# A two-layer mixer and expert trunk: the residual transposed instead of the normed rows, the RMS scale applied at the evictions

**Trace summary.** How to read it: one execution, slowest core, us unless ns; L and a number is a source line. 1 busy time by engine, 2 the same in 40 slices (tenths; PEclk the granted TensorE clock), 3 DMA queues, 4 the chain that set the end, 5 groups by cost and what they waited for, 6 DMA issues and landing times.

```text
span 1516.7 us, 20259 instructions
## 1 busy us (share of the span) xinstructions
PE 1458.7 (96%) x7582; PEld 1228.7 (81%) x7582; DVE 1181.4 (78%) x1018; ACT 989.1 (65%) x955; POOL 10.1 (1%) x21
## 2 busy tenths in 40 slices
PE   6998999998997999999999999999999999999996
PEld 5887999988885888888888878888888887887884
DVE  4777544446865788888898798888889879888886
ACT  5665543336675577677767677767767767776774
POOL 1100000000000000000000000000000000000000
PEclk9999999999998899999999999999999999999998
DMA  9543555364423699899999989999999999999992
GB/s 352 178 145 106 168 193 182 110 188 167 140 84 125 231 376 362 321 365 367 333 346 362 371 307 377 371 314 371 364 321 346 369 348 335 369 367 320 364 375 82
DMA packets 213398, 427.44 MB, mean 282 GB/s; under 512 B 8080, under 2 KB 14240, under 8 KB 213344
## 3 DMA queue, kind: packets, MB, share of 16 engines
q1 hardware_dynamic: 212144, 422.46, 78.5%
q0 software_dynamic: 1200, 4.25, 0.7%
HBM read 424.58 MB, written 2.10 MB: 281 GB/s over the span
## 4 chain that ended last, share of the span: by engine, by line
PE 84%; DVE 8%; ACT 4%; issue 3%; DMA 1%; DVEq 0%; SPq 0%; ACTq 0%
PE ps L1289 81%; ACT w_hi L461 2%; PE ps L1624 2%; DVE x L816 1%; DVE hT_lo L816 1%; DVE w_lo L813 1%; DVE w_lo L808 1%; DMA stage<-w_in_dram 1%; DVE xn L816 0%; PE ps L1306 0%; ACT xn L473 0%; ACT hT_hi L485 0%; ACT w_hi L457 0%; DVE xdt L813 0%; DVE raw L813 0%
## 5 line engine op out<-in xcount | busy, mean ns | idle before, releaser
L813 DVE TENSOR_TENSOR w_lo<-stage,w_hi 128x2048 fp32r<-128x2048 f32 x336 | 764.7, 2289 | 121.8 <-ACT w_hi L461 121.1
L461 ACT ACTIVATE w_hi<-stage 128x2048 fp32r<-128x2048 f32 x336 | 644.9, 1923 | 210.5 <-PE ps L1289 210.5
L1289 PE MATMUL ps<-w_hi,hT_hi 128*128 128x512 f32 (+1 forms) x1088 | 430.1, 395 | 5.7 <-DVE hT_lo L813 3.8
L1289 PE MATMUL ps<-w_hi,hT_lo 128*128 128x512 f32 (+1 forms) x1088 | 422.3, 388 | 0.0
L1289 PE MATMUL ps<-w_lo,hT_hi 128*128 128x512 f32 (+1 forms) x1088 | 421.8, 388 | 0.0
L808 DVE TENSOR_TENSOR w_lo<-stage,w_hi 128x2048 fp32r<-128x2048 f32 (+4 forms) x73 | 148.9, 2044 | 132.9 <-ACT w_hi L457 132.7
L1289 PEld LDWEIGHTS ps<-w_hi,hT_hi 128*128 128x128 f32 x1088 | 205.2, 189 | 51.4 <-issue 10.2
L1289 PEld LDWEIGHTS ps<-w_hi,hT_lo 128*128 128x128 f32 x1088 | 205.1, 188 | 43.1
L1289 PEld LDWEIGHTS ps<-w_lo,hT_hi 128*128 128x128 f32 x1088 | 205.4, 189 | 39.5
L1289 PE MATMUL ps<-w_hi,hid_hi 128*128 128x512 f32 x536 | 212.6, 397 | 0.0
L1289 PE MATMUL ps<-w_lo,hid_hi 128*128 128x512 f32 x536 | 211.8, 395 | 0.0
(11 more groups left out here) (212 smaller groups left out, 911.5 us busy)
## 6 DMA issues: line engine op xcount, KB each, us to landing
stage<-e_gate_dram SPq DMA_DIRECT2D x112, 1024.0 KB, 6.9
stage<-e_up_dram SPq DMA_DIRECT2D x112, 1024.0 KB, 6.8
stage<-e_down_dram SPq DMA_DIRECT2D x112, 1024.0 KB, 6.7
stage<-w_in_dram SPq DMA_DIRECT2D x20, 1024.0 KB, 7.1
stage<-w_gate_dram SPq DMA_DIRECT2D x10, 1024.0 KB, 5.1
stage<-w_up_dram SPq DMA_DIRECT2D x10, 1024.0 KB, 5.1
stage<-w_down_dram SPq DMA_DIRECT2D x10, 1024.0 KB, 4.8
stage<-w_out_dram SPq DMA_DIRECT2D x8, 1024.0 KB, 5.0
```

The source lines that it names most:

```text
L461: return nc.scalar.activation(out, in_, ACT.Copy)
L813: return nc.vector.tensor_tensor(out, a_, b_, op)
L1289: return nc.tensor.matmul(out, lhsT, rhs, start=start, stop=stop, skip_group_check=True)
```

**Starting point.**

- median of 3 runs: 1522.46 us (1518.64 to 1522.97)
- profiled execution, its own time: 1518.47 us
- span of the profile: 1516.7 us
- TensorE (PE) busy: 1458.7 us, 96%
- VectorE (DVE) busy: 1181.4 us, 78%
- ScalarE (ACT) busy: 989.1 us, 65%
- bytes moved: 427.44 MB, mean 282 GB/s
- chain that ended last, by engine: PE 84%, DVE 8%, ACT 4%, issue 3%, DMA 1%

**Reference program.**

```python
def rmsnorm(x, g):
    return x * rsqrt(mean(x * x, -1) + 1e-6) * g

for layer in range(2):                       # x: 256 tokens x 1024, float32
    h = rmsnorm(x, attn_norm[layer])
    proj = h @ w_in[layer]                   # attention, SSM and retention inputs
    ...                                      # three mixers
    x = x + mix @ w_out[layer]
    h = rmsnorm(x, ffn_norm[layer])
    if layer == 0:
        x = x + (silu(h @ w_gate) * (h @ w_up)) @ w_down
    else:
        x = x + moe_swiglu(h, router_w, e_gate, e_up, e_down)   # top 2 of 8 experts
return rmsnorm(x, final_norm)
```

**Change tried.** x itself is transposed (`transpose_x`), in halves of 512 columns, as these are updated, and the factor 1/rms is applied where projections leave PSUM. By token it is a per-partition scale of ScalarE's evictions. Where a projection comes out transposed, VectorE multiplies by a row of 1/rms, the same on all partitions, which TensorE writes to a PSUM bank (`rstd_columns`) and ScalarE copies out (`norm_row`). In the dense FFN the gate is scaled ahead of silu and the down projection at the update of x; the logits and the gathered rows of the experts get the scale too. Weight splits are placed ahead of parts of the norm's work, the first unit is split and used in four parts, and the last dense tile's down projection goes by output block. Identity and gains are loaded first, other constants after two weight units, the parameter rows once the second unit has landed, and the bias rows (`toeplitz`) are formed ahead of the first projection.

```diff
 # sync: first loads
+            sp.dma_start(const[:, 0:P], a["c_const"][:, 0:P]).then_inc(s["ident_in"], 16)
+            sp.dma_start(gains.rearrange("p n k -> p (n k)"), a["p_gains"]).then_inc(s["ident_in"], 16)
...
-            sp.dma_start(const[:], a["c_const"]).then_inc(s["const_in"], 16)
-            sp.dma_start(gains.rearrange("p n k -> p (n k)"), a["p_gains"]).then_inc(s["const_in"], 16)
...
+                if u == 1:
+                    sp.dma_start(const[:, P:], a["c_const"][:, P:]).then_inc(s["const_in"], 16)
 # gpsimd
-            pool.wait_ge(s["x_second_in"], 16)
...
+            pool.wait_ge(landed[1], 16)
 # scalar: layer start
-                norm_roots(2 * c)
                 if c == 0:
+                    transposed_hi(0, IN_ROWS, 0)
+                    split_hi_parts()
                     split_hi(1)
-                    act.wait_ge(s["const_in"], 32)
-                transposed_hi(12 * c, ALL_ROWS[:2], 2 * c)
-                split_hi(1)
-                transposed_hi(12 * c + 2, ALL_ROWS[2:], 2 * c)
-                split_hi(1)
-                split_hi(1)
-                evict(c, R_XS)
-                split_hi(1)
+                    norm_squares(0, 0)
+                    norm_squares(0, 1)
+                    norm_root(0)
...
+                else:
+                    norm_squares(2, 0)
+                    transposed_hi(12, IN_ROWS[:2], 2)
+                    split_hi(1)
+                    transposed_hi(14, IN_ROWS[2:], 2)
+                    split_hi(1)
+                    norm_squares(2, 1)
+                    norm_root(2)
+                split_hi(1)
+                norm_row(2 * c)
 # vector: transposed evictions, FFN norms, dense FFN
+            def evict_t(layer, r):
...
+                if r == R_XS:
+                    tt(raw[:, 0:2, CONV - 1:], two[0], rr, ALU.mult)
+                    last = tt(raw[:, 2:4, CONV - 1:], two[1], rr, ALU.mult)
...
-                update(2 * c, (0, 1, 2, 3), after("out", c, OUT_PAIRS[-1], 0))
-                norm_rows(2 * c + 1)
-                transposed_lo(12 * c + 8, ALL_ROWS, 2 * c + 1)
-                split_lo(2)
+                for i in range(3):
+                    update(2 * c, i, i, False)
+                transposed_lo(12 * c + 8, ALL_ROWS[:2], 2 * c + 1)
+                update(2 * c, 3, 3, False, after("out", c, OUT_PAIRS[-1], 0))
+                if c == 0:
+                    split_lo(1)
+                else:
+                    split(0, 1)
+                transposed_lo(12 * c + 10, ALL_ROWS[2:], 2 * c + 1)
+                norm_mean(2 * c + 1)
+                norm_rstd(2 * c + 1)
...
+                        dve.wait_ge(s["row_ready"], 2)
...
+                        tt(sil[:, 0:cols].rearrange("p (i t) -> p i t", t=S), gate, rr, ALU.mult) \
+                            .then_inc(s["gate_scaled"], 1)
 # vector: router
-            dve.wait_ge(s["xn_hi_done"], 1)
-            tt(xn_lo[:], xn[:], xn_hi[:].bitcast(F32), ALU.subtract).then_inc(s["xn_lo_done"], 1)
-            split(0, 0)
...
             tt(mask2, oh1, oh2, ALU.add).then_inc(s["gap_ready"], 1)
+            dve.wait_ge(s["xn_hi_done"], 1)
+            for tb in range(TB):
+                last = stt(xn_lo[:, tb, :], x[:, tb, :], x_rstd[:, tb:tb + 1], xn_hi[:, tb, :].bitcast(F32),
+                           ALU.mult, ALU.subtract)
+            last.then_inc(s["xn_lo_done"], 1)
 # tensor
+            def transpose_x(m, n, pairs):
...
+                        pe.wait_ge(s["x_ready"], 4 * m - 3 + 2 * n + tb)
+                    for b, bank in pairs[2 * n:2 * n + 2]:
...
+                            last = nc.tensor.transpose(ps[:, bank, c0:c0 + P], x[:, tb, k * P:(k + 1) * P], ident)
...
+            def rstd_columns(m):
+                pe.wait_ge(s["rstd_ready"], m + 1)
+                for tb in range(TB):
+                    last = mm(ps[:, row_bank, tb * P:(tb + 1) * P], x_rstd[:, tb:tb + 1].to_broadcast([P, P]), ident)
+                last.then_inc(s["row_done"], 1)
 # in project_out
                 for tb in range(TB):
+                    if (i, n, tb) == (3, 1, TB - 1):
+                        transpose_x(2 * c + 1, 0, ALL_ROWS)
 # in dense, gate of the first tile
+                                    if (t, base, half, i) == (0, 0, 0, 2):
+                                        transpose_x(1, 1, ALL_ROWS)
 # order at the layer start
-                transpose_all(7 * c)
-                project(c, R_XS, 0)
+                if c == 0:
+                    for n in range(2):
+                        transpose_x(0, n, IN_ROWS)
+                    toeplitz()
+                    project_first()
+                else:
+                    project(c, R_XS, 0)
                 project(c, R_XS, 1)
                 if c == 0:
-                    toeplitz()
+                    pe.wait_ge(s["bias_copied"], 1)
+                    pe.wait_ge(s["const_in"], 16)
+                rstd_columns(2 * c)
```

More of the change, by code:

```diff
@@ L17 @@
 from contextlib import ExitStack
+from itertools import product
 import numpy as np
@@ L351, in trunk, with TRANSPOSED, BY_TOKEN @@
         COMB = (2, 3, 6, 7)
+        def TRANSPOSED(layer, r):
+            return 3 * layer + 1 + (R_XS, R_BCD, R_QK).index(r)
+        def BY_TOKEN(layer, r):
+            return 4 * layer + 1 + (R_RQK, R_VZ, R_RVG, R_Z).index(r)
+        IN_ROWS = [(b, b) for b in range(4)]
         ALL_ROWS = [(b, 4 + b) for b in range(4)]
@@ L458, in split_hi, with split_hi_parts, split @@
                                          ACT.Copy).then_inc(hi_done, 1)
+            def split_hi_parts():
+                nxt[0] += 1
+                act.wait_ge(landed[0], 16)
+                for k in range(KH):
+                    cols = slice(k * TW, (k + 1) * TW)
+                    ins = nc.scalar.activation(w_hi[:, 0, cols], stage[:, 0, cols], ACT.Copy)
+                    ins.then_inc(hi_done if k == KH - 1 else s["first_hi"], 1)
+            def split(q, j):
+                at = (U0 + j) % NST
+                act.wait_ge(landed[at], (q * (NEU // NST) + ((U0 + j) // NST + 1)) * 16)
+                act.wait_ge(used, q * NEU + (U0 + j - NSP + 1))
+                copy(w_hi[:, (U0 + j) % NSP, :], stage[:, at, :]).then_inc(hi_done, 1)
@@ L460, in copy, with norm_squares @@
             def copy(out, in_):
                 return nc.scalar.activation(out, in_, ACT.Copy)
[L463 to L466, removed]
+            def norm_squares(m, n):
+                for tb in range(TB):
                     if m == 0:
                         act.wait_ge(s[("x_in", "x_second_in")[n]], 16)
[L469 to L475, removed]
+                    else:
+                        act.wait_ge(s["x_ready"], 4 * m - 3 + 2 * n + tb)
+                    half = slice(n * TW, (n + 1) * TW)
+                    last = nc.scalar.activation(xn[:, tb, half], x[:, tb, half], ACT.Square,
+                                                accum_out=x_ss[:, n, tb:tb + 1])
+                if n == 1:
+                    last.then_inc(s["ss_done"], 1)
@@ L490, in evict @@
                 pair = 2 * (r % 2)
+                act.wait_ge(s["rstd_ready"], 2 * layer + 1)
                 act.wait_ge(used, after("in", layer, r))
[L492 to L508, removed]
+                dst = {R_VZ: vz[:, :, 0:512], R_RQK: rqk[:], R_RVG: rvg[:], R_Z: vz[:, :, 512:768]}[r]
+                for tb in range(TB):
+                    src = ps[:, pair, tb * S:(tb + 1) * S] if r == R_Z else ps[:, pair + tb, 0:RANGES[r][1]]
+                    last = nc.scalar.activation(dst[:, tb, :], src, ACT.Copy, scale=x_rstd[:, tb:tb + 1])
                 last.then_inc(s["evicted"], 1)
@@ L516, in ssd_tap @@
             def ssd_tap(c, part):
-                act.wait_ge(s["evicted"], NR * c + part + 1)
+                act.wait_ge(s["evicted_t"], TRANSPOSED(c, (R_XS, R_BCD)[part]))
                 act.wait_ge(s["par_in"], 16 * 5)
@@ L702, in _ @@
                 split_hi(2)
-                norm_roots(2 * c + 1)
-                transposed_hi(12 * c + 8, ALL_ROWS, 2 * c + 1)
-                split_hi(2)
                 if c == 0:
+                    split_hi(1)
+                else:
+                    split(0, 0)
+                norm_squares(2 * c + 1, 0)
+                transposed_hi(12 * c + 8, ALL_ROWS[:2], 2 * c + 1)
+                if c == 0:
+                    split_hi(1)
+                else:
+                    split(0, 1)
+                norm_squares(2 * c + 1, 1)
+                transposed_hi(12 * c + 10, ALL_ROWS[2:], 2 * c + 1)
+                norm_root(2 * c + 1)
+                if c == 0:
+                    split_hi(1)
+                    norm_row(1)
                     for t in range(ND):
                         cols = (4 if DENSE[t][1] == TW else 2) * S
[L709 to L714, removed]
+                        split_hi(2 if t else 1)
+                        act.wait_ge(s["gate_scaled"], t + 1)
```

(192 more changed lines are left out.)

77 lines of the change are left out of this document (41 added, 36 removed).

**Estimate beforehand.** TensorE, busy 96% of the span, was taken to set the end, idling mostly at norms. Gains of 21.5 us less 1.5 us of new work: 1522.5 - 21.5 + 1.5 = 1502.5 us; predicted 1502, range 1494 to 1513.

**After the run.** Faster: a run takes 1.3% less time than it did.

The changed kernel takes 1502.84 us (median of 4 runs, 1497.92 to 1503.19) against 1522.72 us for the kernel before (4 runs): a ratio of 0.9869, 95% interval 0.9855 to 0.9884. It is faster by 1.3%, 19.9 us by the medians. The profiled execution took 1497.92 us, its span is 1496.1 us, 20.6 us under the span before.

A forecast was written before the change was run, and what follows sets the result against it.

The forecast's parts named there:

- What bounds it: Whole kernel: TensorE, busy 96% of the span, sets the end and loses time mostly at RMS norms between two projections.
- Norms of the FFN and of layer 1: Norm ahead of the dense FFN: 4.5 us gained of 4.9 us idle; norm of layer 1: 4 us gained.
- Half of x transposed ahead of the last output matmuls: At the norms, x is transposed as each half is updated, half ahead of the last output matmuls; no separate size.
- Start: First projection begins at about 12 to 13 us instead of 16.41, bias rows done before it: 6.5 us gained.
- Norm, router and gather of the experts: Ahead of the experts, xn_lo and the first w_lo also leave the line before the router's logits: 6.5 of 10.7 us gained.
- VectorE as the way to the other side: VectorE's new work, about 16 us over both layers, holds up projections; start's gain lost too: 1525 us; slower 0.04.

**Why the prediction came out right, and which of its terms did not.**

The forecast was 1502 us, 1494 to 1513; 1502.84 us was measured. The sum was right because errors of its terms cancel, and that is luck. The terms are measured between two traces, of 1518.47 and 1497.92 us; the medians lie 4.25 and 4.92 us above these, and no trace shows where the kernel before spends its 4.25.

**What bounds it: right.** The forecast said that TensorE loses its time at the norms and that 1/rms can leave that path. This is the main cause of the result: it gave about half of the 20.6 us between the traces, and the start most of the rest. With the transposes at the three norms inside the program made to wait for 1/rms again, and everything else as changed, the kernel took 1507.63 us instead of 1502.84 by the medians, which probably mix two paces of the start (last section), and 10.0 us more between traces whose starts ran at nearly the same pace. Of these, 9.0 us lie at the norms of the dense FFN and of layer 1, where the change had won 8.5 us.

**Norms of the FFN and of layer 1: 8.5 us forecast, less about 1 us for two row broadcasts; 8.5 us measured, net.** The broadcast at layer 1 took 0.60 us on TensorE.

**Half of x transposed ahead of the last output matmuls: wrong.** The forecast named this as part of the gain. With all sixteen transposes in one block behind the output matmuls, and no wait for 1/rms, the kernel took 1501.94 us, no more than the changed one. VectorE's weight split (2.29 us) ahead of the update of x, and ScalarE's squares (1.34 us) ahead of the splits, take up the time that the early half had. The kernel with one block also has these squares behind the splits, so halves in a better order may still gain; that was not tried.

**Start: 6.5 us forecast, 8.2 us between the traces (a point late in the mixer of layer 0 came at 83.44 us instead of 91.60).** The first projection began at 13.34 us instead of 16.41 (3.07 us; a little later than the 12 to 13 forecast, since the bias rows ended then), and 3.85 us of bias rows left the path behind it. The other 1.2 us were not in the sum: TensorE started a matmul of the first projection every 0.21 us instead of 0.12, at a granted clock of 0.50, from 16.4 to 19.4 us and again behind the bias rows from 33.5 to 36.4 us before, and only once, from about 13.7 to 17.0 us, in the trace after. That reading of the 1.2 us is argued from the clock, not tried alone. With the bias rows alone put behind the first projection again, the point late in the mixer came 6.5 us later in the trace, 2.2 us of which are a wait that this edit made. How much of the 3.07 us comes from transposing without 1/rms, from splitting the first weight unit in parts or from the order of the loads was not taken apart. And the 8.2 us hold for one of two paces of the start: with the same start, but bias rows of 7.19 us instead of 4.14, a kernel reached the point at 88.38 us, a gain of 3.2. Three of the changed kernel's four runs probably had that pace, so that at the median the term may have been too large and not too small.

**Norm, router and gather of the experts: 6.5 us forecast; this term was mis-sized, it is 4.1 us in the trace after and 4.1 to 5.2 us over five traces with the changed code there.** The idle time was reckoned to shrink by 6.5 of 10.7 us. From a point late in layer 1's mixer to the first matmuls of the experts it shrank by 1.8 us, from 14.1 to 12.3 (1.8 to 3.9 over the five traces); the other 2.3 us are busy time, at a higher granted clock. TensorE alone, before and after (stretch, its length, busy, matmuls, granted clock, DMA share, GB/s):

```profile
418.33:514.06 95.73, 81.68 (x455) 0.89 0.34 114
```

```profile
401.65:493.30 91.65, 79.37 (x456) 0.93 0.36 119
```

The chain of the changed kernel shows what keeps TensorE waiting:

```profile
459.10 1.92 ACT w_hi L489
...
461.04 2.29 DVE w_lo L862
463.33 0.80 DVE hT_lo L865 x2
...
464.17 1.67 PE ps L1391 x12
...
468.85 2.39 DVE xn_lo L865 x2
...
471.79 0.40 DVE pick L1288 x2
...
472.65 1.51 PE ps L1391 x6
```

A weight split (2.29 us) stands ahead of the last transposed blocks, and the second part of the gathered rows (2.39 us) stands between the top-2 choice and the picks (the matrices that gather each expert's rows), where only about 1.3 us of TensorE's position matmuls hide it. Other orders of these were not tried. With the wait for 1/rms put back at this norm too, the stretch took 93.03 us, 2.7 us less than before the change: only 1.4 to 2.5 us of the term come from 1/rms leaving the path, and which of the other changes here gave the rest is open.

**VectorE as the way to the other side: it did not come.** Its new work was priced at about 16 us if all of it held up TensorE. Done twice, some 14 us more, it cost 1.0 us by the medians (1503.83 us) and 4.3 us up to a point late in the mixer of layer 1 by the traces, 3.0 of them in the mixer of layer 0, where the chain runs through VectorE.

**What to carry to other kernels.**

A factor per row commutes with the projection behind it: apply it where the result is read, and its statistics run beside the matmuls. Here that alone gave all of the gain at the two norms between the layers' mixers. Splitting the work into halves to start earlier gained nothing here, where other work stood ahead of each half in the queues of the engines between, so read what stands ahead of each half in them. And check a sum term by term at points of the chain that the change leaves alone: here a total within 1 us of the forecast hid terms that were 1.7 us too small and 1.3 to 2.4 us too large. Compare such points only between traces whose starts ran at the same pace: here the pace alone moved one of them by 4.9 us.

**What the runs showed of the hardware.**

The start of one and the same code has two speeds. The eight bias-row matmuls, in the traces of the changed kernel (1497.92 us) and of a kernel that only has the transposes of the later norms in one block (1502.16 us), and so the same start (start us, us, engine, line, operation, tile, count):

```profile
9.26 4.14 PE L1391 MATMUL ps<-qk_t 32*128 32x512 f32 x8
```

```profile
9.37 7.19 PE L1389 MATMUL ps<-qk_t 32*128 32x512 f32 x8
```

The first projection begins at 13.34 us in the one and at 16.49 us in the other, and a run of 132 matmuls late in the mixer of layer 0 begins at 83.44 us in the one and at 88.38 in the other. The other three runs of the changed kernel, near 1503 us, fit the slower start, but they have no trace. The slow start does not show in the clock's record. These are two stretches of 2 us, TensorE alone (busy, matmuls, granted clock, DMA share, GB/s), of the first and of the second kernel:

```profile
15.00:17.00 2.00, 2.00 (x11) 0.50 1.10 390
```

```profile
17.00:19.00 2.00, 2.00 (x11) 1.00 1.05 415
```

Both do 11 matmuls in 2 us, the pace of the lower level (1.2 GHz), while the second is recorded at full clock. A little later the second kernel does 19 of the same matmuls in 2 us at the same record:

```profile
23.00:25.00 2.00, 2.00 (x19) 1.00 1.04 381
```

The Trainium skill, "TensorE: Matmul & The Clock Gate", Part 1, says that the same kernel starts with a different number of slow matmuls from run to run, and that trace events of the clock have been seen to be unreliable; the 7.19 and 4.14 us, and the record of 1.00 at half the pace, agree.

The clock also took back part of the gain at the gather. In the kernel before and in the changed one it is granted at 0.50 as the gather starts, after a stretch in which TensorE mostly waited (busy for 3.19 of the 8.4 us up to 472.6 in the changed kernel); before, the stretches of 4 us behind it read:

```profile
494.50:498.50 4.00, 3.95 (x19) 0.50 0.16 25
498.50:502.50 4.00, 4.00 (x18) 0.50 1.02 380
502.50:506.50 4.00, 4.00 (x16) 0.80 0.32 123
```

and in the changed kernel:

```profile
472.60:476.60 4.00, 3.95 (x19) 0.50 0.15 15
476.60:480.60 4.00, 4.00 (x18) 0.50 0.66 251
480.60:484.60 4.00, 4.00 (x11) 0.50 0.00 0
```

The 80 matmuls took 20.43 us instead of 19.29; in the six other traces, whose gather is the same, they took 19.20 to 20.20 us.
